# Earlier loads and column groups for the opening modulation tiles, an interleaved routing, and inverse roots by one function

### Which function is being tuned?

```python
def rmsnorm(x, g):
    y = x * lax.rsqrt(jnp.mean(x * x, axis=-1, keepdims=True) + RMS_EPS)
    return y * g

# layer 0: modulation of x and of ctx from the conditions
mod = (silu(c) @ ada_w[0] + ada_b[0])
mod_c = (silu(c_ctx) @ ada_w[0] + ada_b[0])
sh1, sc1, g1, sh2, sc2, g2 = jnp.split(mod, 6, axis=-1)
h = rmsnorm(x, norm1_g[0]) * (1 + sc1) + sh1
hc = rmsnorm(ctx, norm1_g[0]) * (1 + csc1) + csh1
...
# routing: 64 experts in 8 groups
scores = sigmoid(u @ w_router)
choice = scores + router_bias
grp_score = lax.top_k(choice.reshape(N, 8, 8), 2)[0].sum(-1)
_, top_grp = lax.top_k(grp_score, 4)
masked = where(expert's group in top_grp, choice, -inf)
_, top_e = lax.top_k(masked, 8)
wts = take_along_axis(scores, top_e); wts = wts / sum(wts) * 2.5
...
shared = (silu(u @ ws_gate) * (u @ ws_up)) @ ws_down
```

### What does the change do?

The sixteen opening tiles get a place each (four in `raw`, six and three in `arena`, three in `work`), so that no load waits for a product. Their products alternate between two column groups of the array; the two partial rows land on partitions 0 and 64, and the turning product adds them with a folded identity. Every Ln and Exp pair of a norm becomes one Abs_reciprocal_sqrt, with a one-element activation that loads its table placed in some spots. The routing's two halves are interleaved step by step on VectorE. The second half of the shared expert's input product stands ahead of the token transposes, and its VectorE product ahead of the token splits. The odd copies of the first gather go from ScalarE to VectorE.

```diff
--- before.py
+++ after.py
@@ -62,7 +62,7 @@
 N_VEC = _layout(VECS, [
     ("cs3", 24), ("mod0", 32), ("modr0", 32), ("modr1", 48), ("modr2", 48), ("sh_x", 8), ("sh_c", 8),
     ("a_x", 8), ("a_c", 8), ("lam2", 2), ("lamx", 2), ("lamn", 1), ("sub_g", 1), ("stat", 32), ("a2", 8),
-    ("a1b", 8), ("a2b", 8), ("a1c", 8), ("a2c", 8), ("A", 32), ("dec", 8),
+    ("a1b", 8), ("a2b", 8), ("a1c", 8), ("a2c", 8), ("A", 32), ("dec", 8), ("warm", 1),
 ])
 
 
@@ -245,6 +245,7 @@
 
         names = ["s_matmul", "s_whi", "s_wlo", "s_act", "s_dve", "s_pool", "s_small", "s_const", "s_x", "s_ctx", "s_out"]
         names += [f"s_raw{i}" for i in range(NRAW + NASIS)] + [f"s_unit{i}" for i in range(8)]
+        names += [f"s_early{i}" for i in range(NRAW, N_EARLY)]
         names += ["s_rows"] + [f"s_row{i}" for i in range(4)]
         names += [f"s_win{i}" for i in range(RING)] + [f"s_wdown{i}" for i in range(RING)]
         sems = {n: ctx.enter_context(nc.semaphore(n)) for n in names}
@@ -386,6 +387,12 @@
         def w_split(m):
             return tile_view(whi[m % NSPLIT], WT[m]), tile_view(wlo[m % NSPLIT], WT[m])
 
+
+        early_raw = raw[:NRAW] + [ar(i * TILE, TILE) for i in range(6)] + [ar(8192 + i * TILE, TILE) for i in range(3)] \
+            + [work[:, i * TILE:(i + 1) * TILE] for i in range(3)]
+        early_row = [acc_ada[i][0][0:66, :] for i in range(2)]
+        fold = vec("stat", 0, 2)[0:66, :]
+
         def unit_raw(r):
 
             i = (r + 4) % 8
@@ -424,17 +431,11 @@
                 e.dma_start(dst, tile_view(I[name][n], spec_of(name, n))).then_inc(*mark(f"s_raw{i}", key, by=16))
 
             def load_early(r):
-                i = r % NRAW
-                if r >= NRAW:
-                    w.wait_ge(*at("early used", r - NRAW))
-                load(i, tile_view(raw[i], early_spec(r)), "early_tiles", r, "early", r)
+                e.dma_start(tile_view(early_raw[r], early_spec(r)), tile_view(I["early_tiles"][r], early_spec(r))).then_inc(
+                    *mark(f"s_raw{r}" if r < NRAW else f"s_early{r}", ("early", r), by=16))
 
             def load_w(m):
-                prev = N_EARLY + m - NRAW
-                if prev >= N_EARLY:
-                    w.wait_ge(*at("lo", prev - N_EARLY))
-                else:
-                    w.wait_ge(*at("early used", prev))
+                w.wait_ge(*at("lo", m - NRAW) if m >= NRAW else at("early used", m))
                 load((N_EARLY + m) % NRAW, w_raw(m), "tiles", m, "w", m)
 
             def load_unit(r):
@@ -518,6 +519,8 @@
             w = Waits(e)
             for t, v in ((ones_1, 1.0), (ones_d, 1.0 / D), (ones_g, 1.0 / 256), (ones_h, 1.0 / P)):
                 e.memset(t[:, :], v).then_inc(*mark("s_pool", ("ones", v)))
+            for i in range(2):
+                e.memset(early_row[i], 0.0).then_inc(*mark("s_pool", ("early 0", i)))
             for i in range(2):
                 e.memset(unit_row[i], 0.0).then_inc(*mark("s_pool", ("rows 0", i)))
             w.wait_ge(*at("csT"))
@@ -622,21 +625,23 @@
             conds = vec("cs3", 0, 16).rearrange("p (n k) -> p n k", n=2)
 
             def early(b):
-                o = take(w, "row", b)[0:2, 0:256]
+
+                o = take(w, "row", b)
                 for r in (2 * b, 2 * b + 1):
                     w.wait_ge(*at("early", r))
-                    v = tile_view(raw[r % NRAW], early_spec(r))
+                    v = tile_view(early_raw[r], early_spec(r))
                     for k in range(4):
                         kk = r % 2 * 4 + k
-                        ins = e.matmul(o, conds[:, :, kk], v[:, k, :], start=kk == 0, stop=kk == 7)
+                        c = k % 2 * 64
+                        ins = e.matmul(o[c:c + 2, 0:256], conds[:, :, kk], v[:, k, :], start=kk < 2, stop=kk >= 6)
                     ins.then_inc(*mark("s_matmul", ("early used", r), *([("full", "row", b)] if r % 2 else [])))
 
             def early_turn(b):
                 w.wait_ge(*at("free", "row", b))
-                rows = acc_ada[b % 2][0][0:2, :]
+                w.wait_ge(*at("fold"))
                 o = take(w, "mod0", b)
                 for j in range(2):
-                    ins = e.matmul(o[:, 2 * j:2 * j + 2], rows[:, j * P:(j + 1) * P], ident[0:2, 0:2], start=True, stop=True)
+                    ins = e.matmul(o[:, 2 * j:2 * j + 2], early_row[b % 2][:, j * P:(j + 1) * P], fold, start=True, stop=True)
                 ins.then_inc(*mark("s_matmul", ("full", "mod0", b)))
 
             w.wait_ge(*at("const"))
@@ -910,9 +915,9 @@
 
             shared_in(0)
             logits()
+            shared_in(1)
             for q in range(4):
                 tokens(q)
-            shared_in(1)
             ones = ones_1[:, 0:1].to_broadcast([P, P])
             w.wait_ge(*at("mask", 1))
             o = take(w, "rank")
@@ -959,6 +964,7 @@
 
             def pair_in(p):
                 w.wait_ge(*at("free", "g", p // 4, KD - 1))
+                w.wait_ge(*at("free", "g", p // 4, KD - 2))
                 w.wait_ge(*at("exp in", 2 * p))
                 w.wait_ge(*at("exp in", 2 * p + 1))
                 o = take(w, "pin", p)
@@ -1058,9 +1064,11 @@
 
             def rsqrt(tag, v, y):
                 w.wait_ge(*at("ve", tag))
-                act(y, v, ACT.Ln, ("ln", tag))
-                w.wait_ge(*at("ln", tag))
-                act(y, y, ACT.Exp, ("y0", tag), scale=-0.5)
+                act(y, v, ACT.Abs_reciprocal_sqrt, ("y0", tag))
+
+            def load_rsqrt():
+
+                e.activation(vec("warm"), ones_1[:, 0:1], ACT.Abs_reciprocal_sqrt)
 
             def squares(name, tag):
                 def evac(blk):
@@ -1089,12 +1097,17 @@
             e.dma_start(ctxT, I["ctxT"].rearrange("(k p) t -> p k t", p=P)).then_inc(*mark("s_ctx", ("ctxT",), by=16))
             w.wait_ge(*at("small"))
             act(vec("cs3"), small[:, 0:24], ACT.Silu, ("cs3",))
+            w.wait_ge(*at("ones", 1.0))
+            load_rsqrt()
 
             def early_rows(b):
                 w.wait_ge(*at("full", "row", b))
                 if b >= 2:
                     w.wait_ge(*at("full", "mod0", b - 2))
-                act(acc_ada[b % 2][0][0:2, :], bank("row", b)[0:2, 0:256], ACT.Copy, ("free", "row", b))
+                else:
+                    w.wait_ge(*at("early 0", b))
+                act(early_row[b % 2][0:2, :], bank("row", b)[0:2, 0:256], ACT.Copy)
+                act(early_row[b % 2][64:66, :], bank("row", b)[64:66, 0:256], ACT.Copy, ("free", "row", b))
 
             for b in range(3):
                 early_rows(b)
@@ -1180,10 +1193,7 @@
                 act(osq[:, p:p + 2, :], oT[:, p:p + 2, :], ACT.Square, ("osq", p))
             for p in range(0, 8, 2):
                 w.wait_ge(*at("free", "om", p + 1))
-                act(ors[:, p:p + 2, :], osq[:, p:p + 2, :], ACT.Ln, ("oln", p))
-            for p in range(0, 8, 2):
-                w.wait_ge(*at("oln", p))
-                act(ors[:, p:p + 2, :], ors[:, p:p + 2, :], ACT.Exp, ("oy0", p), scale=-0.5)
+                act(ors[:, p:p + 2, :], osq[:, p:p + 2, :], ACT.Abs_reciprocal_sqrt, ("oy0", p))
             for p in range(0, 8, 2):
                 w.wait_ge(*at("of", p))
                 act(on.hi[:, p:p + 2, :], ors[:, p:p + 2, :], ACT.Copy, ("onhi", p))
@@ -1309,9 +1320,7 @@
                     hi_to(STAGE["xp"][4] + AHEAD)
                     xp_out(1)
                     w.wait_ge(*at("free", "gm", 7))
-                    act(gy_, gv_, ACT.Ln, ("gln",))
-                    w.wait_ge(*at("gln"))
-                    act(gy_, gy_, ACT.Exp, ("gy0",), scale=-0.5)
+                    act(gy_, gv_, ACT.Abs_reciprocal_sqrt, ("gy0",))
                 if q >= 2:
                     for n in range(8 * (q - 2), 8 * (q - 2) + 8, 2):
                         w.wait_ge(*at("yn", n + 1))
@@ -1350,11 +1360,13 @@
                     w.wait_ge(*at("in used", 4 * j - 5))
                 act(xs[j % 2][:, k, :], bank("g", j, k)[:, :], ACT.Copy, ("free", "g", j, k))
 
-            for k in range(KD):
+            for k in range(0, KD, 2):
                 gathered(0, k)
             for p in range(NPAIR):
                 w.wait_ge(*at("full", "pin", p))
                 act(sg[p % 2], bank("pin", p)[:, 0:256], ACT.Silu, ("sg", p))
+                if p == NPAIR - 1:
+                    load_rsqrt()
                 w.wait_ge(*at("full", "turned", p))
                 act(hidT[p % 2], bank("turned", p)[:, 0:256], ACT.Copy, ("hidT", p))
                 if p // 4 < NPAIR // 4 - 1:
@@ -1499,6 +1511,8 @@
                 bb = sm("ada_b0", 2 * b, 2 * b + 2).rearrange("p (j o) -> p j o", o=1).to_broadcast([P, 2, 2])
                 tt(mod0[:, 2 * b:2 * b + 2, :], src, bb, ALU.add, ("free", "mod0", b))
 
+            w.wait_ge(*at("const"))
+            tt(fold, ident[0:66, 0:2], ident[0:66, 64:66], ALU.add, ("fold",))
             early_out(0)
             early_out(1)
             norm("x", nr[:, :])
@@ -1842,68 +1856,98 @@
```

(148 more changed lines are left out.)

### What does the profiler show before the change?

The page is one execution under the profiler, slowest core; times in us unless marked ns, Lnnn a source line. Parts: engine busy times, 40 slices in busy tenths (PEclk is TensorE's granted clock), DMA queues, the critical chain, the costliest instruction groups (busy, mean ns, idle before and its releaser), DMA issues.

```text
span 2055.2 us, 30498 instructions
## 1 busy us (share of the span) xinstructions
PE 1902.9 (93%) x12663; PEld 1444.7 (70%) x12663; DVE 1090.1 (53%) x2161; ACT 760.3 (37%) x1221; POOL 49.4 (2%) x73
## 2 busy tenths in 40 slices
PE   7799968999898999799886998799999999999997
PEld 3687568999797999699776998644545444444443
DVE  0855677777797877588767456421222222122213
ACT  2424644443434443465454434222222222222212
POOL 0000000000000000000106100000000000000000
PEclk9999989999899999899998999899999999999999
DMA  6456436777676787355432556378787887878782
GB/s 243 150 188 217 173 125 208 262 258 261 211 245 198 264 265 255 108 174 166 150 108 94 175 177 236 123 286 328 279 363 294 345 320 287 327 303 363 291 331 78
DMA packets 91594, 474.15 MB, mean 231 GB/s; under 512 B 10032, under 2 KB 13232, under 8 KB 73024
## 3 DMA queue, kind: packets, MB, share of 16 engines
q1 hardware_dynamic: 87776, 464.95, 62.2%
q0 software_dynamic: 1312, 4.23, 0.6%
q10 hardware_dynamic: 2368, 3.02, 0.4%
HBM read 546.58 MB, written 1.08 MB: 266 GB/s over the span
## 4 chain that ended last, share of the span: by engine, by line
PE 86%; DVE 8%; ACT 4%; issue 1%; DMA 0%; POOL 0%; ACTq 0%; DVEq 0%; POOLq 0%
PE bank L968 16%; PE bank L564 14%; PE bank L565 13%; PE bank L566 13%; PE bank L991 8%; PE bank L1000 5%; PE bank L956 4%; DVE arena L1400 2%; PE bank L631 2%; PE bank L701 1%; DVE wlo L1387 1%; ACT L1043 1%; DVE nsq L1391 1%; PE bank L721 1%; DVE arena L1391 1%
## 5 line engine op out<-in xcount | busy, mean ns | idle before, releaser
L564 PE MATMUL bank<-low,whi 128*128 128x256 f32 (+1 forms) x1664 | 489.4, 294 | 55.3 <-DVE low L1391 31.7
L566 PE MATMUL bank<-low,wlo 128*128 128x256 f32 (+1 forms) x1664 | 483.4, 291 | 0.0
L1387 DVE TENSOR_TENSOR wlo<-raw,whi 128x1024 fp32r<-128x1024 f32 x310 | 372.9, 1213 | 171.3 <-ACT whi L1039 170.9
L565 PE MATMUL bank<-low,whi 128*128 128x256 f32 x1536 | 440.1, 287 | 0.0
L1039 ACT ACTIVATE whi<-raw 128x1024 fp32r<-128x1024 f32 x310 | 321.3, 1044 | 245.2 <-PE bank L566 240.7
L564 PEld LDWEIGHTS bank<-low,whi 128*128 128x128 f32 x1664 | 325.6, 196 | 61.4 <-issue 40.4
L566 PEld LDWEIGHTS bank<-low,wlo 128*128 128x128 f32 x1664 | 325.5, 196 | 2.5
L565 PEld LDWEIGHTS bank<-low,whi 128*128 128x128 f32 x1536 | 300.7, 196 | 0.1
L1043 ACT ACTIVATE work<-bank 128x256 f32<-128x256 f32 (+1 forms) x215 | 85.0, 398 | 475.8 <-PE bank L968 296.2
L565 PE MATMUL bank<-top,whi 128*128 128x256 f32 (+1 forms) x800 | 234.9, 294 | 0.0
L564 PE MATMUL bank<-top,whi 128*128 128x256 f32 x672 | 194.7, 290 | 15.5 <-DVE top L1391 15.5
(11 more groups left out here) (265 smaller groups left out, 2744.3 us busy)
## 6 DMA issues: line engine op xcount, KB each, us to landing
raw<-in_tiles SPq DMA_DIRECT2D x302, 512.0 KB, 4.1
arena<-in_exp_in SPq DMA_DIRECT2D x48, 2048.0 KB
raw<-in_raw_tiles SPq DMA_DIRECT2D x98, 512.0 KB, 4.4
arena<-in_exp_down SPq DMA_DIRECT2D x48, 1024.0 KB
raw<-in_exp_in SPq DMA_DIRECT2D x24, 2048.0 KB, 8.0
split_f<-in_exp_in SPq DMA_DIRECT2D x24, 2048.0 KB
raw<-in_exp_down SPq DMA_DIRECT2D x24, 1024.0 KB, 8.0
nsq<-in_exp_down SPq DMA_DIRECT2D x24, 1024.0 KB
```

What stands on the lines that cost most here:

```text
L564: e.matmul(o, ah, bh, start=first, stop=False)
L565: e.matmul(o, ah, bl, start=False, stop=False)
L566: return e.matmul(o, al, bh, start=False, stop=last)
L1387: e.tensor_tensor(lo, w_raw(n), hi.bitcast(F32), ALU.subtract).then_inc(*mark("s_wlo", ("lo", n)))
```

### How fast was the old version?

| | |
|---|---|
| time, median of 3 | 2054.15 us (2049.42 to 2054.27) |
| profiled execution's own time / its span | 2056.98 us / 2055.2 us |
| busy: TensorE, VectorE, ScalarE | 93%, 53%, 37% |
| chain that ended last: PE, DVE, ACT | 86%, 8%, 4% |
| first product of the opening starts | 8.31 us |
| last VectorE read of a turned block, start | 58.03 us |
| last turning products (L639), start and length | 56.86 us, 1.13 us |
| first product of the next stage (L564) starts | 68.56 us |
| the two means of the opening (L581) | 5.31 and 5.41 us |
| TensorE at L884 waited for VectorE's `top` (L1391) | 8.9 us, once |
| ScalarE table loads | 36, 46.2 us together |

### What was expected?

TensorE was taken to bound the kernel (93% busy), so time is won only where it stands still or runs loosely packed. Opening 16, norms 12, sub-norm 3 and routing 7 sum to 38 us, giving 2016 us, range 2005 to 2029.

### Did it help?

The edit saved 1.6% of the run time.

| | before | after |
|---|---|---|
| time, median | 2054.21 us (2049.42 to 2057.24) | 2021.63 us (2016.87 to 2022.83) |
| ratio | | 0.9839 (95% interval 0.9815 to 0.9864) |
| span of the profiled execution | 2055.2 us | 2021.0 us |

A forecast was written before the change was run, and what follows sets the result against it.

The forecast's parts named there:

- The norms: Seven norms after the opening: one function with its table loaded ahead drops 1.7 us each; 12 us won.
- The sub-norm of the attention: Attention's sub-norm: four instructions and a load fewer on ScalarE, about 3 us won.
- The opening: Start of kernel: paired products, transfers (34 us) become the limit, last turned row at 41 us, not 57.5 to 58; 16 us won.
- The sixteen places: Opening's tile loads: they no longer wait for places, so transfer becomes the limit; part of the opening's 16 us.
- The way to slower: Eleven roots each cost two further 1.28 us loads (28 us), opening starves, TensorE's clock falls: 2064 us; slower 0.02.
- The routing: Before the experts: shared half moved ahead runs during routing, which shrinks from 8.0 to about 5 us; about 7 us won.
- Sharing the gather's copies: First gather: halving its copies gives nothing, as TensorE paces it.

### Why was the prediction right in its total and wrong in its split?

The prediction gave 2016 us, 2005 to 2029; measured were 2021.63, so the gain was 32.6 us where 38 were forecast. The main cause of the gain is the single root function: with Ln and Exp put back in every norm and all else kept, the kernel took 2036.53 us, so 14.9 of the 32.6 us are its own (15.8 when each kernel is compared with the kernel before on its own chip). Next come the column groups and the interleaved routing: with both undone it took 2030.27 us, 8.6 us more (10.3 by the same comparison), of which the traces put 3.5 in the routing. The routing's order put back alone cost 2.5 us (3.4). Together these parts are 26.0 us by medians and 29.5 by the comparison on one chip; what is left of the 32.6 no run shows by itself.

That the total came so near is in part luck. In the traces the opening gave 7.5 us less than forecast, while the routing gave 3.5 us more and the grouped norm, which was not in the sum, 3.2 us: 37.4 us against 38. Another 3.2 us, not forecast either, were given back between the places where TensorE waits, and the span fell by 34.2.

- **The norms, 12 us forecast for seven: right.** The step was that a norm loses a table load of 1.28 us and an instruction of 0.42. TensorE's wait fell from about 7.7 to 5.9 us at five of them, from 5.75 to 4.00 us at the sixth, and the end moved 1.8 us closer to the last mean: 12.3 us.
- **The sub-norm of the attention, 3 us: right.** Its wait fell from 15.45 to 12.57 us.
- **The grouped norm, left out: missed.** ScalarE's two passes of 1.9 us and the load between them became one pass, and 3.2 us came off between its last mean and the next projection. The step that was left out stood in the trace of before: ScalarE's two passes start at 1089.00 and 1092.23 us, and VectorE's Newton step waits for them until 1094.17.
- **What the function gives back, left out: missed.** Its waits are worth 18 us, but putting it back cost 14.9. Exp's table, which every old norm had left loaded, has to be loaded in the attention, with a wait of TensorE of 0.5 us behind it. Another 1 us is chance: with Ln and Exp put back the two means of the opening took 0.9 us less and the first projection started 1.0 us earlier. The rest was not traced to a cause. One candidate is out: behind the first norm after the attention TensorE stayed at its lower clock for longer than in the kernel before, but it did so with Ln and Exp put back as well (the numbers stand in the last section), so that is not the function's doing.
- **The opening, 16 us forecast, 8.5 in the trace: wrong in size.** The forecast said that the transfers, 34 us of them, become the bound, and that the last row of modulation is turned into a column at 41 us. Two steps held. The column groups did what was said: the 128 products fell from 31.7 to 16.5 us. The transfers took about what was said: the last of the sixteen tiles was issued at about 11.8 us and landed some 19.4 us later, near 31 us, and ctx landed at 32.6. What failed is the step from there to 41 us, which counted no wait of TensorE. Its own work behind a start at 8.5 us, blocks (15.9 us from start to start), turns (4.6) and means (12.0), comes to 41.0 us already. It also stood 8.2 us, 5.9 for x with its square and 2.3 for the square of ctx, against 3.5 before, and 0.3 at the last row, which came at 49.5. The slower products of before had covered most of that chain (x lands, 1.9 us of square, mean). The mean of x also ran in part at the lower clock, 6.7 us instead of 5.3.
- **Can the 8 us be had by moving one thing? Not by either of the two that were tried.** With x loaded on the tiles' queue it landed at 16.0 instead of 20.3 us, and TensorE stood 7.0 us, now in part for a tile. With both means later in TensorE's order it stood 5.2 us, and 1.9 us more at the end for the norm of ctx. The clock gave the means different lengths, so they are taken off: the first projection less both means stands at 48.9 and 47.2 us in these two, and at 47.9 and 47.2 in two traces of the changed opening. Both at once was not tried.
- **The sixteen places: nearly nothing of the total.** With the ring of four put back and the column groups kept the kernel took 2021.85 us against 2021.63. The forecast had counted the waiting for places as a cost; in the opening it is at most about 3 us, since the unthrottled tiles slow x: it landed at 20.3 us with them, at 13.4 in the ring. The Trainium skill, page "DMA: Bandwidth & Descriptors", section "Queues, rings and completion order", says that a DMA engine takes packets from its queue rows in turn; x on ScalarE's queue beside a long line of tiles on the other is such a case, and the landing times here agree.
- **The way to slower: did not come.** It said that Square and Copy would each need their own table beside the new function. The table loads fell from 36 to 22 instead. TensorE did fall to the lower clock in the opening, where it waited for x (granted clock 0.66 from 15 to 30 us), but not for the tiles.
- **The routing, 7 us forecast, 10.5 in the trace.** The mechanism was right: with the order of the shared half put back the stretch from the shared expert to the first expert grew by 3.6 us and TensorE waited 5.8 us for VectorE again, as against 8.9 in the kernel before; with the halves one after the other it grew by 3.5. The remaining 3 us were not foreseen: the first gather took 7.55 us at a granted clock of 1.00, where it had taken 10.3 at 0.73. Sharing the gather's copies between ScalarE and VectorE was forecast to give nothing; no run undid it, but TensorE's wait behind the gather was 0.7 us before and 0.8 after, and inside the gather it waited for no copy in either.

The table loads bear on one statement of the Trainium skill. The page "ScalarE: Activation LUTs", section "Table sets: the hidden batching unit", says that Ln followed by Exp needs one load, since one set holds both. The kernel before paid a load of 1.28 us between them in every norm (for instance at 1267.88 us, between the Ln at 1267.44 and the Exp at 1269.17). The measurement decides: as built here, Ln and Exp were two loads per norm, and the kernel went from 36 loads to 22.

### What carries over to other kernels?

Look at each serial norm for a table load between two ScalarE instructions; one function with its table loaded ahead won 1.75 us each time, and it pays only where an engine on the chain waits for it. Before calling a stretch bound by transfers, add up the other engine's own queue, with the waits that its slower work had been covering. When two traces differ in a stretch of some tens of microseconds, compare a group of instructions common to both first: here the same sixteen passes differed by 3 us.

### What did the hardware show that was not expected?

Behind a wait, the stretch at the lower clock was not always equally long, for the same work. In the kernel before and after, these are the two stretches of 3 us from the first product behind the norm at 320 us (before) and 309 us (after), with waits of 7.7 and 5.9 us. Of before:

```profile
320.70:323.70 3.00, 2.73 (x11) 2.44 (x12) 2.93 (x7) 0.63 (x1) 0.00 (x0) 0.50 0.02 5
323.70:326.70 3.00, 3.00 (x23) 3.00 (x23) 2.65 (x4) 2.18 (x3) 0.00 (x0) 0.81 0.00 0
```

Of after:

```profile
309.10:312.10 3.00, 2.68 (x11) 2.42 (x12) 2.93 (x7) 0.63 (x1) 0.00 (x0) 0.50 0.02 5
312.10:315.10 3.00, 3.00 (x16) 3.00 (x16) 2.65 (x4) 1.58 (x2) 0.00 (x0) 0.50 0.00 0
```

The second stretch ran at 0.81 before and at 0.50 after, the lower of the two levels, 1.2 GHz, and did 23 and 16 products. Neither the root function nor the length of the wait explains it: with Ln and Exp put back, TensorE waited 7.7 us again, and the second stretch still ran at 0.50 and did 17 products; in five more kernels with the new function and waits of 5.9 us it ran at 0.50 to 0.67. The gather before the experts is the other case. Of after, from the first product of the shared output on:

```profile
1278.00:1289.20 11.20, 9.33 (x64) 8.83 (x64) 3.82 (x15) 0.38 (x1) 0.00 (x0) 0.86 0.01 2
1289.20:1297.60 8.40, 7.58 (x34) 5.97 (x34) 4.15 (x7) 3.47 (x5) 0.00 (x0) 1.00 0.94 363
```

With the order of the shared half put back, the clock was 0.74 from behind the wait for VectorE to the first product of the shared output, 1.00 from there to the gather, and 1.00 in the gather; with everything as before it was 0.83, 0.81 and, in the gather, 0.73:

```profile
1318.95:1329.98 11.03, 10.34 (x32) 8.03 (x33) 3.77 (x6) 4.82 (x9) 0.00 (x0) 0.73 0.95 379
```

The Trainium skill, page "TensorE: Matmul & The Clock Gate", section "Part 1: The HAM clock gate (the "warmup" mystery)", says that the cost of the low clock varies between runs of one kernel; the means of 3.72 to 6.73 us in one and the same opening agree. Why the gather fell to the low clock in the kernel before and in none of the others is left open: no run here sets the clock apart from the waits.
